# Output projection: its two products per weight tile take 512 and 128 token columns instead of 320 and 320

## The chip, the cores and the metric

The kernel runs on one core of one Trainium2 chip. The metric is the device time of one execution in microseconds (us), the median of three runs. Where single instructions are spoken of, times are in nanoseconds (ns).

## What is computed

One inference step of a one-layer diffusion backbone on 640 tokens of width 1024: 128 context tokens (new requests, cached states zero) and 512 latent tokens (cached states given). Both go through the same weights; only the modulation vectors (from `c_ctx` or `c`) differ. Cut to what matters:

```
x = x + 0.5 * g1 * swiglu(modulate(rms_norm(x, nw[0]), sh1, sc1), ffn1_w13, ffn1_w2)
h = modulate(rms_norm(x, nw[1]), sh2, sc2)
proj = h @ w_in                      # split into retention and HGRN2 inputs and two gates
y_ret = (retention, both directions, head norm, silu gate) @ w_ret_proj
y_hg  = (HGRN2, both directions, head norm, silu gate) @ w_hg_proj
merged = sigmoid(gr) * y_ret + sigmoid(gh) * y_hg
x = x + g2 * (merged @ w_o)          # the output projection: the change is here
x = x + 0.5 * g3 * swiglu(modulate(rms_norm(x, nw[2]), sh3, sc3), ffn2_w13, ffn2_w2)
y = rms_norm(x, final_norm_w)
```

`w_o` is 1024x1024. Its product for all 640 tokens is the stage called "wo" in the kernel.

## The kernel before, in words

**Layout.** Everything is held with features on the 128 partitions and tokens along the free axis: `x`, `h_hi`, `h_lo` are [128, 8, 640] (the last two with two columns more). The 128 context tokens are columns 0 to 127, the latent ones 128 to 639. A product puts a 128x128 tile of weights into the array as the stationary operand and streams token columns past it; the result is [128 output features, columns] in PSUM. A PSUM bank holds 512 f32 columns, and 640 tokens don't fit into one, so `acc[0]` and `acc[1]` have two banks each, and each product is made in two instructions of `HT` = 320 columns, one for each bank (`products`, L397 to L407).

**Precision.** Each f32 operand is split into a high part in the fp32r type and the rest, `w_lo` and `h_lo`. Three products are summed: w_hi x h_hi, w_hi x h_lo, w_lo x h_hi. So one slab of weights (1024 inputs by 128 outputs, 8 tiles) takes 8 x 3 x 2 = 48 matmuls, and each of them loads its 128x128 weights itself (a load on the row "PEld" and a matmul on the row "PE"). The scan stages of the two mixers use plain f32 operands instead, in products of 128 or 256 columns.

**Slabs.** Weights come in a stream of slabs (`PHASES`, L66). SP loads each into one of three `raw` slots (L370), POOL (at places ACT and DVE) splits it into `w_hi` (L378, L388) and `w_lo` (L380, L394), PE multiplies, and two accumulators `acc[0]` and `acc[1]` alternate. A split waits until the slab that used its slot before is done on PE (`slab_done`), and PE waits for the split (`split_done`) and for its accumulator (`evacuated`). All PE instructions stand in one order written out by hand.

**The output projection.** After the last gate slabs ("gend") PE makes 8 slabs "wo" (L2398, L2399), one for each 128 output features, from `h_hi` and `h_lo`, which hold the merged mixer output at this point (L2455 on ACT, L2192 on DVE). The first slab waits tile by tile for the low parts. When a slab is done, DVE adds it to the residual stream, `residual_tile` (L722 to L734), in three pieces: context columns, the rest of bank 0, bank 1; for each x = acc * mod + x. Behind each slab ACT and DVE make the scaled tiles `u_hi` (L745) and `u_lo` (L753) and the squares for norm 3 (L635, L643). These are `tail_stats_act` and `tail_stats_dve` with n = 2.

**What follows.** PE goes straight on with the first slabs of the second feed-forward part, `project_scaled` (L422 to L444), which reads `u_hi` and `u_lo` tile by tile; after tile 4 of its first slab it sums the squares over the partitions with a matrix of ones (`norm_pe`, L654).

`products` and `residual_tile` serve every slab stage; the constant `HT` sets the cut of all of them.

Of the kernel before, what the change touches and what calls it, by code (L numbers as in the profile page):

```python
# [34 lines left out]
P = 128  # L35
D_MODEL = 1024
KT = D_MODEL // P
CTX, LAT = 128, 512
T = CTX + LAT
NT = T // P  # L40
HT = T // 2
D_FF = 2816
RET_HEADS, RET_DK, RET_DV = 4, 128, 256
HG_HEADS, HG_DK, HG_DV = 8, 128, 128
# [162 lines left out]
def build(nc, d):  # L207

    ctx = ExitStack()
    with ctx:  # L210
        def sb(name, shape, dt=F32, scope=ctx):
            return scope.enter_context(nc.sbuf_tensor(name, shape, dt))
# [24 lines left out]
        stage = ExitStack()  # L237
        pair_out = [sb("pair_out", [P, 4, HT], F32, stage)]
        stage.close()
# [14 lines left out]
        stage = ExitStack()  # L254
        t_hi, t_lo = sb("t_hi", [P, 3, KT // 2, HT], F32R, stage), sb("t_lo", [P, 3, KT // 2, HT], F32R, stage)
        ada_raw = sb("ada_raw", [P, ADA_SLOTS, D_MODEL], F32, stage)
# [6 lines left out]
        pair_out = [pair_out[0][:], t_sum]  # L263
        pair_p1 = log_ms[:, 0:HT]
        pair_dump = [t.rearrange("p a n -> p (a n)")[:, 0:D_MODEL] for t in pair_out]
# [57 lines left out]
        acc = [ctx.enter_context(nc.psum_tensor(f"acc{g}", [P, 2, 512], F32)) for g in range(2)]  # L323
        mix = [ctx.enter_context(nc.psum_tensor(f"mix{g}", [P, 2, 512], F32)) for g in range(2)]
        acc_v = [a[:, :, 0:HT] for a in acc]
        mix_v = [m[:, :, 0:HT] for m in mix]
        mix_r = [m[:].rearrange("p b n -> p (b n)") for m in mix]
# [62 lines left out]
        def split_lo_dve(dve, name, p, i):  # L390
# [3 lines left out]
            dve.tensor_tensor(w_lo[:, slot, wide], raw[:, slot, wide], w_hi[:, slot, wide].bitcast(F32),  # L394
                              ALU.subtract).then_inc(split_done, 1)

        def products(pe, name, p, k, src_hi, src_lo, k_tiles=KT, banks=(0, 1)):  # L397

            _, slots, sets, _, _, _ = ST.phase[name]
            s, g = slots[p], sets[p]  # L400
            for n, (w, r) in enumerate(((w_hi, src_hi), (w_hi, src_lo), (w_lo, src_hi))):
                tile = r[k] if isinstance(r, list) else r[:, k, :]
                for b in banks:
                    last = pe.matmul(acc[g][:, b, 0:HT], w[:, s, k * P:(k + 1) * P], tile[:, b * HT:(b + 1) * HT],  # L404
                                     start=(k == 0 and n == 0), stop=(k == k_tiles - 1 and n == 2))
            if k == k_tiles - 1:
                last.then_inc(half_done if banks == (0,) else slab_done, 1)  # L407

        def project(pe, name, p, i, src_hi, src_lo, k_tiles=KT, ks=None, tiles_done=None):

            ks = ks or range(k_tiles)
            if ks[0] == 0:
                pe.wait_ge(split_done, ST.after(name, p, i))
                pe.wait_ge(evacuated[ST.phase[name][2][p]], ST.uses(name, p, i))
            for k in ks:
                if tiles_done:
                    pe.wait_ge(tiles_done[0], tiles_done[1] + k + 1)
                products(pe, name, p, k, src_hi, src_lo, k_tiles)  # L420
# [25 lines left out]
        def tail_halves(pe, name, n, src_hi, src_lo, k_tiles, use):  # L446

            i = KT // 4 - 1
            for p in (2, 3):
                pe.wait_ge(split_done, ST.after(name, p, i))  # L450
                pe.wait_ge(evacuated[ST.phase[name][2][p]], ST.uses(name, p, i))
                for k in range(k_tiles):
                    products(pe, name, p, k, src_hi, src_lo, k_tiles, banks=(0,))
            for p in (2, 3):
                for k in range(k_tiles):
                    products(pe, name, p, k, src_hi, src_lo, k_tiles, banks=(1,))
                    if p == 2 and k == k_tiles // 2:
                        norm_pe(pe, n, 0, use)

        def projected(eng, name, p, i):  # L460
            eng.wait_ge(slab_done, ST.after(name, p, i))
# [146 lines left out]
        def segments(b):  # L608

            return {None: ((0, CTX, 0), (CTX, T, 1)), 0: ((0, CTX, 0), (CTX, HT, 1)), 1: ((HT, T, 1),)}[b]  # L610
# [111 lines left out]
        def residual_tile(dve, name, i, p, part, b=None, n=0):  # L722

            g = ST.phase[name][2][p]
            tile = i * 4 + p
            if b == 0:
                dve.wait_ge(half_done, p - 1)
            else:
                projected(dve, name, p, i)
            for lo, hi, e in {None: ((0, CTX, 0), (CTX, HT, 1), (HT, T, 1))}.get(b) or segments(b):  # L730
                src = acc[g][:, lo // HT, lo % HT:lo % HT + hi - lo]
                last = dve.scalar_tensor_tensor(out=x[:, tile, lo:hi], in0=src, scalar=mod[:, part, tile, e:e + 1],  # L732
                                                in1=x[:, tile, lo:hi], op0=ALU.mult, op1=ALU.add)
            last.then_inc(half_evac if b == 0 else evacuated[g], 1)  # L734

        def residual(dve, name, i, part):

            for p in range(4):
                residual_tile(dve, name, i, p, part)
# [25 lines left out]
        def tail_stats_dve(dve, n, part, use):  # L765

            name = LAST[n]
            z_hi, z_lo = Z_TILES[n]
            dve.wait_ge(z_pad, 2 * n - 1)
            if n == 2:  # L770
                dve.wait_ge(part_lo, 3 * KT)
            dve.tensor_tensor(z_lo[:, :, T:T + 2], mod[:, 3 * n, :, :], z_hi[:, :, T:T + 2].bitcast(F32), ALU.subtract).then_inc(z_pad, 1)
            for k in range(KT):
                residual_tile(dve, name, k // 4, k % 4, part)
                if k:
                    scaled_lo_dve(dve, n, k - 1)
                if k >= 3:
                    square_add(dve, n, k - 1)
            scaled_lo_dve(dve, n, KT - 1)
            dve.wait_ge(split_done, ST.index(Z_NEXT[n], 2, 0) + CREDIT)  # L780
            split_lo_dve(dve, Z_NEXT[n], 2, 0)
            norm_newton_dve(dve, n, None, use)
# [128 lines left out]
        def norm4_dve(dve, use):  # L911

            name = LAST[3]
            dve.wait_ge(split_done, ST.index(LAST_SLABS, 2, 0) + CREDIT)
            for k in range(6):
                residual_tile(dve, name, k // 4, k % 4, G3)
                split_lo_dve(dve, LAST_SLABS, (k + 2) % 4, (k + 2) // 4)
                if k >= 3:
                    square_add(dve, 3, k - 1)
            residual_tile(dve, name, STEP, 2, G3, 0)  # L920
            square_add(dve, 3, 5)
            residual_tile(dve, name, STEP, 3, G3, 0)
            square_add(dve, 3, 6, 0)
            norm_newton_dve(dve, 3, 0, use)
            residual_tile(dve, name, STEP, 2, G3, 1)
            for k in range(2):
                final_dve(dve, k, 0)
            square_add(dve, 3, 6, 1)
            for k in range(2, 4):
                final_dve(dve, k, 0)  # L930
            residual_tile(dve, name, STEP, 3, G3, 1)
            for k in range(4, KT):
                final_dve(dve, k, 0)
            norm_newton_dve(dve, 3, 1, use)
            for k in range(KT):
                final_dve(dve, k, 1)
# [520 lines left out]
        def u_base(f, c):  # L1457
            return (f - 1) * (D_FF // P) + sum(FF_CHUNKS[:c])

# [1066 lines left out]
def _tiles(w):  # L2526

    kt, n = w.shape[0] // P, w.shape[1] // P
    return w.reshape(kt, P, n, P).transpose(2, 1, 0, 3).reshape(n, P, kt * P)
# [13 lines left out]
def _up(w13, c):  # L2543
    t = _tiles(w13)
    n = D_FF // P
    lo = sum(FF_CHUNKS[:c])
# [69 lines left out]
```

## Time and profile before

| | |
|---|---|
| median of 3 runs | 1879.44 us (1878.75 to 1880.7) |
| profiled execution, span from first to last instruction | 1881.5 us |
| PE (matmul) busy | 1846.2 us, 98% |
| DVE, ACT, POOL busy | 1339.3, 713.4, 393.9 us |
| mean granted clock of TensorE | 0.996 of full speed |

The profile gives no time of the profiled execution other than its span. PE and PEld are the two halves of TensorE: matmuls and weight loads, which overlap. The recorded lengths of matmuls overlap too, since they are pipelined: a stream is read from the distance between starts, or from a stage's length divided by its count, and not from a recorded length. Granted clock 1.00 is 2.4 GHz and 0.50 is 1.2 GHz.

### The profile page before, as it was taken

Reading aid. Unit: us, or ns where it says so; the run is one execution under the profiler, and the core shown is the slowest. Engines: PE = TensorE matmul, PEld = TensorE weight load, DVE = VectorE, ACT = ScalarE, POOL = GpSimd, SP = SyncE. Lnnn points to the kernel's source line nnn. Section 1 sums busy time; section 2 is a strip of 40 time slices with the busy share of each in tenths; the row PEclk is TensorE's granted clock in tenths of the full one; section 3 lists DMA queues with packets and bytes.
Section 4 is the critical chain, followed back from the end, with each engine's and each line's share of the span. In section 5 each row is a group of like instructions: output and inputs, shape, how many; then the busy total and the mean of one; then the engine's idle time right before and its main releaser. Section 6 shows DMA issues by size and latency. Waiting matters only on the chain.

```text
span 1881.5 us, 32203 instructions
## 1 busy us (share of the span) xinstructions
PE 1846.2 (98%) x12564; PEld 1809.8 (96%) x12564; DVE 1339.3 (71%) x2110; ACT 713.4 (38%) x1089; POOL 393.9 (21%) x210
## 2 busy tenths in 40 slices
PE   6999999999999999999999999999999999999997
PEld 1999999999999999999999999999999999999997
DVE  5778999985698888888854444654748778836855
ACT  3224442442376666666542224000124144403432
POOL 0450010005200000000043333555542610050010
PEclk9999999999999999999999999999999999999999
DMA  7333225221221111112142221333321422221311
GB/s 309 119 128 129 85 98 200 81 89 58 79 73 57 52 49 61 50 59 72 62 138 82 96 76 46 136 132 125 133 68 68 142 104 84 98 74 74 124 45 68
DMA packets 50455, 179.73 MB, mean 96 GB/s; under 512 B 6960, under 2 KB 11696, under 8 KB 45872
## 3 DMA queue, kind: packets, MB, share of 16 engines
q1 hardware_dynamic: 43776, 168.88, 25.9%
q10 hardware_dynamic: 6576, 9.43, 1.7%
q8 instruction: 71, 1.16, 0.3%
q14 instruction: 32, 0.26, 0.0%
HBM read 170.94 MB, written 4.72 MB: 93 GB/s over the span
## 4 chain that ended last, share of the span: by engine, by line
PE 92%; DVE 3%; ACT 3%; issue 1%; DMA 1%; ACTq 0%; SPq 0%; DVEq 0%
PE acc L404 57%; PE acc L1178 12%; PE mix L1178 9%; PE mix L1830 4%; PE acc L437 3%; PE mix L507 1%; ACT x_norm L1382 1%; PE mix L1862 1%; PE mix L2149 1%; PE mix L1849 1%; PE mix L2133 1%; DMA ada_head<-ada_scale_dram 1%; PE mix L1857 0%; PE mix L2144 0%; PE mix L654 0%
## 5 line engine op out<-in xcount | busy, mean ns | idle before, releaser
L378 POOL TENSOR_SCALAR w_hi<-raw 128x1024 fp32r<-128x1024 f32 x103 | 125.8, 1222 | 1410.0 <-PE acc L404 797.2
L404 PE MATMUL acc<-h_hi,w_hi 128*128 128x320 f32 x1664 | 394.9, 319 | 7.5 <-DVE h_lo L712 4.4
L404 PE MATMUL acc<-h_hi,w_lo 128*128 128x320 f32 x1664 | 382.4, 311 | 0.0
L404 PE MATMUL acc<-h_lo,w_hi 128*128 128x320 f32 x1664 | 382.2, 311 | 0.0
L404 PEld LDWEIGHTS acc<-h_hi,w_hi 128*128 128x128 f32 x1664 | 277.9, 190 | 11.7 <-issue 5.2
L404 PEld LDWEIGHTS acc<-h_hi,w_lo 128*128 128x128 f32 x1664 | 281.8, 190 | 0.0
L404 PEld LDWEIGHTS acc<-h_lo,w_hi 128*128 128x128 f32 x1664 | 281.6, 190 | 0.0
L380 POOL TENSOR_TENSOR w_lo<-raw,w_hi 128x1024 fp32r<-128x1024 f32 x103 | 269.2, 2614 | 8.6
L404 PE MATMUL acc<-u_hi,w_hi 128*128 128x320 f32 x704 | 163.8, 310 | 1.9 <-DVE w_lo L394 1.0
L404 PE MATMUL acc<-u_hi,w_lo 128*128 128x320 f32 x704 | 163.5, 310 | 0.0
L404 PE MATMUL acc<-u_lo,w_hi 128*128 128x320 f32 x704 | 163.4, 310 | 0.0
L732 DVE SCALAR_TENSOR_TENSOR x<-acc,mod,x 128x128 f32<-128x128 f32 (+1 forms) x168 | 63.7, 433 | 120.2 <-PE acc L404 120.1
L1158 ACT ACTIVATE w_hi<-pair_sum 128x512 fp32r<-128x512 f32 x128 | 80.3, 632 | 150.2 <-DVE pair_sum L1144 59.7
L404 PEld LDWEIGHTS acc<-u_hi,w_hi 128*128 128x128 f32 x704 | 118.8, 188 | 4.0 <-DVE w_lo L394 2.0
L1178 PE MATMUL mix<-h_lo,w_hi 128*128 128x320 f32 x384 | 119.1, 310 | 0.0
L1178 PE MATMUL mix<-h_hi,w_lo 128*128 128x320 f32 x384 | 119.0, 310 | 0.0
L404 PEld LDWEIGHTS acc<-u_hi,w_lo 128*128 128x128 f32 x704 | 118.9, 189 | 0.0
L404 PEld LDWEIGHTS acc<-u_lo,w_hi 128*128 128x128 f32 x704 | 118.7, 188 | 0.1
L1178 PE MATMUL mix<-h_hi,w_hi 128*128 128x320 f32 x384 | 118.8, 309 | 0.0
L1178 PE MATMUL acc<-t_hi,w_hi 128*128 128x320 f32 x384 | 118.8, 309 | 0.0
L1178 PE MATMUL acc<-t_hi,w_lo 128*128 128x320 f32 x384 | 118.6, 309 | 0.0
L1178 PE MATMUL acc<-t_lo,w_hi 128*128 128x320 f32 x384 | 118.5, 309 | 0.0
(314 smaller groups left out, 3613.3 us busy)
## 6 DMA issues: line engine op xcount, KB each, us to landing
raw<-w_dram SPq DMA_DIRECT2D x176, 512.0 KB, 3.8
pair_raw<-wp_dram SPq DMA_DIRECT2D x32, 1024.0 KB, 4.9
ada_raw<-ada_dram SPq DMA_DIRECT2D x56, 512.0 KB, 4.4
ada_head<-ada_scale_dram SPq DMA_DIRECT2D x8, 512.0 KB, 15.2
ada_head<-ada_shift_dram SPq DMA_DIRECT2D x8, 512.0 KB, 15.2
x<-x_dram SPq DMA_DIRECT2D x2, 1280.0 KB, 9.1
ret_swap<-pre ACTq DMA_DIRECT2D x32, 80.0 KB, 4.2
y_dram<-x SPq DMA_DIRECT2D x16, 160.0 KB, 1.9
```

The source lines that it names most:

```text
L378: pool.tensor_scalar(w_hi[:, slot, :], raw[:, slot, :], 1.0, 1.0, ALU.mult, ALU.mult).then_inc(hi_done, 1)
L380: pool.tensor_tensor(w_lo[:, slot, :], raw[:, slot, :], w_hi[:, slot, :].bitcast(F32), ALU.subtract).then_inc(split_done, 1)
L404: last = pe.matmul(acc[g][:, b, 0:HT], w[:, s, k * P:(k + 1) * P], tile[:, b * HT:(b + 1) * HT], start=(k == 0 and n == 0), stop=(k == k_t ...
L437: last = pe.matmul(acc[g][:, b, 0:wide], w[:, s, k * P:(k + 1) * P], r[:, k, b * HT:b * HT + wide], start=(k == 0 and m == 0), stop=(k == ...
L507: last = pe.matmul(head_out[SC1][0:2, b, :], c_col[:, k, :], ada_head[:, KT + k, b * 512:(b + 1) * 512], start=(k == 0), stop=(k == KT - 1))
L732: last = dve.scalar_tensor_tensor(out=x[:, tile, lo:hi], in0=src, scalar=mod[:, part, tile, e:e + 1], in1=x[:, tile, lo:hi], op0=ALU.mult, ...
L1158: act.activation(w_hi[:, slot, lo:lo + HALF_W], pair_weight(j, kind), ACT.Copy).then_inc(pair_hi, 1)
L1178: last = pe.matmul(bank, w[:, slot, cols], t[:, k, :], start=(k == 0 and n == 0), stop=(k == HALF_K - 1 and n == 2))
L1382: last = act.activation(x_norm[:, tile, lo:hi], x_norm[:, tile, lo:hi], ACT.Identity, bias=mod[:, 6 * f - 6, tile, e:e + 1])
L1830: last = pe.matmul(mix_r[g][:, cols], ks[:, cols], qs[:, cols], start=True, stop=True)
L1849: last = pe.matmul(mix[w][:, 1, j * P:(j + 1) * P], k_tok[:, w, j, :], v_tok[:, c, :], start=True, stop=True)
L1862: last = pe.matmul(mix_r[0][:, cols], st, q_lev[:, (LEVELS + w) % 2, cols], start=False, stop=(w == 1))
```

## The change

The stage "wo" alone gets another cut: columns 0 to 511 go into bank 0 and columns 512 to 639 into bank 1. All other stages keep 320 and 320. The pieces of the residual addition follow: (0, 128), (128, 512), (512, 640) in "wo", as before elsewhere. The numbers of instructions, loads, waits and semaphore increments are the same.

```diff
+WIDE = 512
...
+        def column_cut(name):
+
+            return WIDE if name == "wo" else HT
+
         def products(pe, name, p, k, src_hi, src_lo, k_tiles=KT, banks=(0, 1)):
...
                 tile = r[k] if isinstance(r, list) else r[:, k, :]
+                cut = column_cut(name)
                 for b in banks:
-                    last = pe.matmul(acc[g][:, b, 0:HT], w[:, s, k * P:(k + 1) * P], tile[:, b * HT:(b + 1) * HT],
+                    lo, hi = ((0, cut), (cut, T))[b]
+                    last = pe.matmul(acc[g][:, b, 0:hi - lo], w[:, s, k * P:(k + 1) * P], tile[:, lo:hi],
                                      start=(k == 0 and n == 0), stop=(k == k_tiles - 1 and n == 2))
...
-            for lo, hi, e in {None: ((0, CTX, 0), (CTX, HT, 1), (HT, T, 1))}.get(b) or segments(b):
-                src = acc[g][:, lo // HT, lo % HT:lo % HT + hi - lo]
+            cut = column_cut(name)
+            for lo, hi, e in {None: ((0, CTX, 0), (CTX, cut, 1), (cut, T, 1))}.get(b) or segments(b):
+                src = acc[g][:, lo // cut, lo % cut:lo % cut + hi - lo]
                 last = dve.scalar_tensor_tensor(out=x[:, tile, lo:hi], in0=src, scalar=mod[:, part, tile, e:e + 1],
                                                 in1=x[:, tile, lo:hi], op0=ALU.mult, op1=ALU.add)
```

## Rows read from the trace of the kernel before

**Rows 1.** The profile's page: busy time of the engines, and TensorE's granted clock

```profile
PE 1846.2 (98%) x12564; PEld 1809.8 (96%) x12564; DVE 1339.3 (71%) x2110; ACT 713.4 (38%) x1089; POOL 393.9 (21%) x210
...
PEclk9999999999999999999999999999999999999999
```

**Rows 2.** Chain that ended last, 1368 to 1440 us: start, length (us), what

```profile
1367.92 56.76 PE acc L404 x384
1424.68 4.43 PE acc L437 x30
1429.11 3.23 PE mix L654 x12
```

**Rows 3.** Stretches 1368:1396 and 1396:1424, busy us of PE, PEld, DVE, ACT, POOL, clock, DMA

```profile
1368.00:1396.00 28.00, 28.00 (x192) 28.00 (x191) 12.22 (x17) 7.06 (x12) 15.25 (x8) 1.00 0.24 76
1396.00:1424.00 28.00, 28.00 (x192) 28.00 (x191) 17.26 (x24) 6.58 (x12) 15.54 (x8) 1.00 0.21 75
```

**Rows 4.** Line L404 from 1367.7 to 1424.7: ns min/median/max, and who waited for it

```profile
L404 PEld LDWEIGHTS acc<-h_hi,w_lo x128: 187/188/192, 1368.2 to 1424.2; 128*128 128x128 f32 x128
L404 PE MATMUL acc<-h_hi,w_lo x128: 302/310/314, 1368.3 to 1424.4; 128*128 128x320 f32 x128
...
  POOL w_hi L378: 32.3, 5
  DVE x L732: 26.3, 8
```

**Rows 5.** Timeline of PE, 380 to 381 us: start us, length us

```profile
380.00 0.31 PE L1178 MATMUL mix<-h_hi,w_hi 128*128 128x320 f32 x1
380.15 0.31 PE L1178 MATMUL mix<-h_lo,w_hi 128*128 128x320 f32 x1
380.29 0.31 PE L1178 MATMUL mix<-h_hi,w_lo 128*128 128x320 f32 x1
```

**Rows 6.** Timeline of PEld, same stretch

```profile
380.15 0.19 PEld L1178 LDWEIGHTS mix<-h_hi,w_lo 128*128 128x128 f32 x1
380.30 0.19 PEld L1178 LDWEIGHTS mix<-h_hi,w_hi 128*128 128x128 f32 x1
```

**Rows 7.** Timeline of PE from 46 us, and that stretch's busy times and clock

```profile
46.65 0.73 PE L404 MATMUL acc<-h_lo,w_hi 128*128 128x320 f32 x2
47.18 0.73 PE L404 MATMUL acc<-h_hi,w_lo 128*128 128x320 f32 x2
...
46.65:49.85 3.20, 3.20 (x13) 3.20 (x13) 0.50 1.02 408
```

**Rows 8.** f32 products of 256 columns and transposes, timeline of PE

```profile
979.99 3.19 PE L2133 MATMUL mix<-ret_v,ret_ktok 128*128 128x256 f32 x14
...
931.97 1.03 PE L1841 MATMUL mix<-ident,hg_klev 128*128 128x128 f32 x8
```

**Rows 9.** f32 products of 128 columns: timeline, then ns min/median/max of L1830

```profile
928.85 0.61 PE L1830 MATMUL mix<-hg_qlev,hg_klev 128*128 128x128 f32 x4
...
L1830 PEld LDWEIGHTS mix<-hg_qlev,hg_klev x560: 186/192/192, 543.5 to 929.1; 128*128 128x128 f32 x187
L1830 PE MATMUL mix<-hg_qlev,hg_klev x560: 270/275/372, 543.5 to 929.2; 128*128 128x128 f32 x187
...
L1830 PE MATMUL mix<-hg_q,hg_ksum x80: 270/275/295, 538.2 to 903.6; 128*128 128x128 f32 x80
```

**Rows 10.** Loads and products of other lines, ns min/median/max

```profile
L1841 PEld LDWEIGHTS mix<-ident,hg_klev x64: 138/140/143, 569.1 to 932.6; 128*128 128x128 f32 x64
L1841 PE MATMUL mix<-ident,hg_klev x64: 270/272/273, 569.2 to 932.7; 128*128 128x128 f32 x64
...
L2133 PE MATMUL mix<-ret_v,ret_ktok x64: 377/379/382, 980.0 to 1146.5; 128*128 128x256 f32 x64
```

**Rows 11.** Timeline of DVE behind the last slab, 1424 to 1431 us, and of PE

```profile
1424.72 1.13 DVE L732 SCALAR_TENSOR_TENSOR x<-acc,mod,x 128x128 f32<-128x128 f32 x3 [4.30 <-PE acc L404]
1425.77 3.20 DVE L753 SCALAR_TENSOR_TENSOR u_lo<-x,mod,u_hi 128x128 fp32r<-128x128 f32 x2
1428.89 0.82 DVE L643 TENSOR_TENSOR sq_sum<-sq_sum,square 128x640 f32<-128x640 f32 x1
...
1428.95 2.32 PE L654 MATMUL mix<-sq_sum,ones 128*128 128x320 f32 x8
```

**Rows 12.** Timeline: the last merged tile on DVE, then a pair of POOL's splits

```profile
1370.66 2.14 DVE L2192 TENSOR_TENSOR h_lo<-sig_buf,h_hi 128x640 fp32r<-128x640 f32 x1 [0.81 <-ACT h_hi L2455]
...
1382.32 1.05 POOL L378 TENSOR_SCALAR w_hi<-raw 128x1024 fp32r<-128x1024 f32 x1 [6.11 <-PE acc L404]
1383.45 2.42 POOL L380 TENSOR_TENSOR w_lo<-raw,w_hi 128x1024 fp32r<-128x1024 f32 x1
```

## The prediction, made before the changed kernel was run

> **What bounds the kernel now.** I read the busy times first: PE is busy 98% of the span at full clock [rows 1]. Then the chain that ended last, over the stage: it is PE alone, 384 products in 56.76 us, then the next stage at once [rows 2]. The stretches confirm it: 192 products in 28 us twice, clock 1.00, while DVE, ACT and POOL are partly idle [rows 3]. The line view gives the reverse of a wait: PE waits for nobody, DVE and POOL wait for PE [rows 4]. So in this stage the time is the distance between two products, 56.76 us / 384 = 147.8 ns, and nothing else. A change to that distance moves the end of the kernel by the same amount.
>
> **What makes the 147.8 ns.** At 2.4 GHz 320 columns take 133.3 ns, which leaves 14.5 ns. At half clock the same product takes (47.18 - 46.65) / 2 = 265 ns [rows 7], which is 320 / 1.2 = 267 within the rows' rounding: there nothing is left over. So columns set the distance, plus a small surcharge at full clock. f32 products of 256 columns stand (3.19 - 0.379) / 13 = 216 ns apart [rows 8, 10]; that is two clocks a column, 213.3, and 2.9 ns. Only the fp32r products, one clock a column, pay the larger surcharge.
>
> Then the weights. In the one-by-one timeline each product's load starts together with the product ahead of it (380.15 with 380.15, 380.30 with 380.29) and never earlier [rows 5, 6]. It is one load ahead, no more. At 320 columns the load has 147.8 ns of cover. **How long must it have?** The nearest row is the f32 product of 128 columns: records (0.61 - 0.275) / 3 = 112 ns apart, each with its own load of 192 ns recorded length [rows 9]. Transposes stream the same two clocks a column with loads of 140 ns, and stand (1.03 - 0.272) / 7 = 108 ns apart [rows 8, 10]. The fp32r load is recorded with 188 ns [rows 4], so it is of the f32 kind. 112 ns is therefore the shortest distance at which such a load has been seen to keep up. That it is also its limit is my inference: the f32 pair with the long load is a few ns slower than the one with the short load.
>
> The Trainium skill ("TensorE: Matmul & The Clock Gate", LDWEIGHTS) gives a load as its columns over 1.2 GHz, whatever the matmul: 107 ns for 128 columns. With its gap of N / 2.4 + 2.5 ns an estimate by that page is 216 + 107 against 2 x 136 ns for a pair, 51 ns more, or 9.8 us over the stage. By the load rule the rows' 112 ns agree, while its 136 ns for 320 columns doesn't hold here (147.8).
>
> **The change part by part.** Nothing is added or removed: 192 pairs of 320 + 320 become 192 pairs of 512 + 128. A pair costs 2 x 147.8 = 295.6 ns now.
>
> The 512-column product. Columns alone are 213.3 ns. Lower bound: with the 2.6 ns or so that the f32 streams pay, 216 ns. If the whole surcharge is fixed: 213.3 + 14.5 = 228 ns. Upper bound: all in proportion, 147.8 x 1.6 = 236.5 ns. I take 2.6 ns fixed and the rest in proportion, (147.8 - 2.6) x 1.6 + 2.6 = 235 ns, because the f32 rows show so small a fixed part.
>
> The 128-column product. Columns alone are 53.3 ns, and under it the next pair's load must come in. Lower bound 56 ns (the load doesn't matter). Upper bound 147.8 ns: no stream of fp32r products at full clock is seen shorter. I take 112 ns, the row with the same load.
>
> Sum: 235 + 112 = 347 ns, 51.4 ns more than 295.6; times 192 is **+9.9 us**. With the low 512 and 112: 328, +32.4 ns, +6.2 us. With both upper bounds: 384.3, +88.7 ns, +17.0 us.
>
> The residual addition. Three DVE instructions over 640 columns before and after, 1.13 us [rows 11]; the pieces are 128, 384, 128 instead of 128, 192, 320. I cost it at nothing: DVE was idle 26.3 us in 8 waits for PE [rows 4]. Only behind the last slab is cover thin: the square sum ends at 1429.71, and PE needs it at its fifth ones-product, about 1428.95 + 4 x 0.269 = 1430.03 [rows 11]. I bound it at -0.1 to +0.3 us.
>
> Waits and queues. None is added. The first slab needs the last merged tile's low part, there at 1372.80 [rows 12], at tile 7, about 1367.9 + 7 x 0.887 = 1374.1 now and 1375.2 with the slower pairs: more cover. POOL's split starts when a slab ends and is done 3.5 us later [rows 12], under a slab of 7.1 us on PE; with 8.3 us it has more. Slower PE makes none of these late. SP's loads run ahead behind the same semaphores. After the stage everything starts later by the sum, in the same order, so nothing gives the time back.
>
> **Against which time.** The profiled span is 1881.5 us, 0.1% over the median of 1879.44. The stage's 56.76 us would differ by 0.06 us at that ratio, so I add the sum to the median: 1879.4 + 9.9 = **1889.3 us**.
>
> **Rivals.**
> **A, the short product falls to the f32 rate.** Not one fp32r product of fewer than 320 columns is in the trace; all short ones are f32. Those of L1830 are 5 tiles x 8 rounds x 8 heads = 320 products and have 560 + 80 = 640 records [rows 9], so one costs 2 x 112 = 224 ns. If a short fp32r product is handled the same way, a pair costs 235 + 224 = 459 ns, +163 ns, +31.4 us: 1910.8 us. For it: nothing seen excludes it. Against it: the clock count of the 320-column ones is one a column, and nothing shows that it depends on their number. Chance 0.13.
> **B, columns are all that counts.** The load hides under 53 ns, or is brought in earlier under the 512, and the surcharge stays: the pair keeps its 640 columns and 295.6 ns. 1879.4 us. Against it stand rows 5 and 6: the load starts with the product ahead. Chance 0.06.
> **C, faster.** As B, and the 12 ns above the f32 streams' surcharge are what a load costs a product that it runs beside, and vanish once loads are spread otherwise. Place: the switch from each product to the next. Price: (216 + 56) - 295.6 = -23.6 ns a pair, -4.5 us, 1874.9 us. It decides if the load of the long product starts ahead of the short one. Chance 0.04. The same page of the Trainium skill (architectural detail, and the back-to-back gap) says that a matmul can begin before its load completes, and gives 81 and 131 ns for sustained products of 128 and 512 columns. By these figures the estimate would be 16 us less; the 147.8 ns at 320 columns, more than both, speaks against using them here.
> **D, partly hidden.** The load keeps up at less than 112 ns, some 70 to 100, for instance as the product starts before the whole load is in: +2 to +7 us. Chance 0.07, half of it within 0.2%.
>
> **How the numbers follow.** The forecast (load bound under the short product, +6.2 to +17.0 us) has 0.70, A 0.13, B 0.06, C 0.04, D 0.07. 0.2% is 3.8 us, about what a measurement of this kernel can tell from no change. Faster: C, 0.04. Same: B and half of D, 0.09. Slower: forecast, A, half of D, 0.87. The range runs from just under B, 1879.0, to the upper end of the forecast, 1896.4; it leaves out A and C, 0.17. The forecast's own range is 1885.6 to 1896.4.
>
> **What would show it.** Right: the stage lasts 66.6 us instead of 56.76; starts alternate at 235 and 112 ns; the load of a long product starts with the short one and the long one starts as that load is through; spans ahead of and behind the stage unchanged. 512 at 228 or 216 ns would correct the surcharge alone. A would show two records for a short product, or some 220 ns after each. B and C would show starts under 70 ns after the short one. A new idle time of PE before L654 or L437 would make my "nothing gives or takes" wrong, and so would a clock under 1.00 in the stage.

## The result, and the profile after

| | before | after |
|---|---|---|
| median | 1879.97 us (4 runs, 1878.75 to 1880.7) | 1890.13 us (4 runs, 1889.61 to 1890.8) |
| ratio | | 1.005, 95% interval 1.0038 to 1.0062 |
| profiled execution: span | 1881.5 us | 1888.2 us (its own time: 1889.97) |
| output projection, time per product | 147.8 ns | 172.4 ns |

The change makes the kernel 10.2 us slower by these medians, 7.1 to 11.7 us by the interval. The forecast was 9.9 us and 1889.3 us.

The chain that ended last, from 1368 to 1440 us, in the changed kernel (its lines stand 7 or 8 further down: L411 is L404 of before, L661 is L654, L740 is L732):

```profile
1367.90 63.44 PE acc L411 x368
1431.35 4.49 PE acc L444 x30
1435.84 3.23 PE mix L661 x12
```

It is PE alone, as in [rows 2], and the next two pieces take nearly the same time (4.49 us for 4.43, 3.23 for 3.23). 63.44 / 368 is 172.4 ns a product where it was 147.8; over 384 products that is 66.2 us against 56.8, **9.4 us more**. Two stretches of 28 us in the stage (busy us of PE, PEld, DVE, ACT, POOL, then clock and DMA), which answer to [rows 3]:

```profile
1366.00:1394.00 28.00, 28.00 (x165) 24.46 (x164) 11.49 (x17) 7.07 (x12) 14.59 (x8) 1.00 0.23 75
1394.00:1422.00 28.00, 28.00 (x165) 24.45 (x164) 14.46 (x18) 4.93 (x9) 14.59 (x8) 1.00 0.20 65
```

165 products instead of 192 in the same time, at clock 1.00. PE still counts as 100% busy: its recorded lengths overlap, so the busy share can't show the loss. It is the load row that has come to 24.5 us: the loads come in pairs, with a hole between. The timeline shows them one by one, first PE, then PEld. A row with x2 is two records; its length runs from the first start to the last end:

```profile
1389.82 0.50 PE L411 MATMUL acc<-h_hi,w_hi 128*128 128x512 f32 x2
1390.16 0.51 PE L411 MATMUL acc<-h_lo,w_hi 128*128 128x512 f32 x2
1390.50 0.50 PE L411 MATMUL acc<-h_hi,w_lo 128*128 128x512 f32 x2
```

```profile
1390.10 0.30 PEld L411 LDWEIGHTS acc<-h_lo,w_hi 128*128 128x128 f32 x2
1390.45 0.30 PEld L411 LDWEIGHTS acc<-h_hi,w_lo 128*128 128x128 f32 x2
1390.79 0.30 PEld L411 LDWEIGHTS acc<-h_hi,w_hi 128*128 128x128 f32 x2
```

Each row of PE is a long product and the short one behind it, and they repeat every 0.345 us. The short product starts at 1390.10: the row of 1389.82 ends at 1390.32, and a short product is recorded with 0.22 us. Of each pair of loads (190 ns each as recorded) the first, for the long product, starts at 1390.10 too; the second starts 0.30 - 0.19 = 0.11 us later. Between 1390.10 and 1390.21 the array streams 128 columns, worth some 60 ns by an estimate from the products of 320 and 512 columns (below), and for the rest of the 0.11 us the next product waits for its weights. That is the loss; that the load makes it is what the experiments test.

The line view of the stage, for [rows 4]: DVE's and POOL's waits for PE grew, and PE has no idle time.

```profile
L411 PEld LDWEIGHTS acc<-h_lo,w_hi x128: 187/191/192, 1365.3 to 1430.5; 128*128 128x128 f32 x128
...
  POOL w_hi L379: 41.8, 5
  DVE x L740: 35.7, 8
```

The difference of the profiled spans is 6.7 us, not 9.4. The missing 2.7 us lie ahead of the stage, in the execution of before. Its first product of the stage starts at 1367.76 us, that of the changed kernel at 1365.03:

```profile
1367.76 0.45 PE L404 MATMUL acc<-h_hi,w_hi 128*128 128x320 f32 x2
```

```profile
1365.03 0.45 PE L411 MATMUL acc<-h_hi,w_hi 128*128 128x512 f32 x2
```

The stage ends 1431.35 - 1424.68 = 6.7 us later, as much as the kernel. Of the 2.7 us the execution of before has lost 0.3 by 955 us, and the rest between 955 and 985. Its stretch from 965 to 985 us, and the same of the changed kernel:

```profile
965.00:985.00 20.00, 17.79 (x107) 17.13 (x106) 13.12 (x28) 7.50 (x19) 6.90 (x4) 0.91 0.31 87
```

```profile
965.00:985.00 20.00, 18.73 (x123) 18.07 (x122) 15.12 (x32) 7.54 (x16) 6.92 (x4) 1.00 0.43 124
```

The execution of before had more PE idle time here and a granted clock of 0.91, the changed one 1.00. PE's longest wait in it, and the same wait in the changed kernel:

```profile
971.28 0.56 PE L404 MATMUL acc<-h_hi,w_hi 128*128 128x320 f32 x2 [2.21 <-ACT pre L1966]
```

```profile
970.04 0.56 PE L411 MATMUL acc<-h_hi,w_hi 128*128 128x320 f32 x2 [1.27 <-ACT pre L1974]
```

The wait is 0.9 us longer, and from 972.0 to 975.4 us the granted clock of before is 0.50, which costs another 1.5 us. No instruction of this stretch is touched by the change. Of the eleven executions profiled beside that of before, only two show the lower clock here (those of `long_only` and `short_only`, below, whose instructions up to this point are the same), so it comes and goes from one execution to the next.

### The profile page after: what moved, and what is told of

Read it like the earlier page. It is cut to its first block, busy times and chain, and to the rows that moved or that the text cites. A ratio compares the mean times of both kernels' runs of the same rounds, so it can differ in the third digit from the quotient of the medians.

```text
span 1888.2 us, 32203 instructions
## 1 busy us (share of the span) xinstructions
PE 1853.7 (98%) x12564; PEld 1809.3 (96%) x12564; DVE 1337.6 (71%) x2110; ACT 713.4 (38%) x1089; POOL 394.1 (21%) x210
## 4 chain that ended last, share of the span: by engine, by line
PE 92%; DVE 3%; ACT 3%; issue 1%; DMA 1%; ACTq 0%; SPq 0%; DVEq 0%
PE acc L411 57%; PE acc L1186 12%; PE mix L1186 9%; PE mix L1838 4%; PE acc L444 3%; PE mix L514 1%; ACT x_norm L1390 1%; PE mix L1870 1%; PE mix L2157 1%; PE mix L1857 1%; PE mix L2141 1%; DMA ada_head<-ada_scale_dram 1%; PE mix L1865 0%; PE mix L2152 0%; PE mix L661 0%
## 5 line engine op out<-in xcount | busy, mean ns | idle before, releaser
L411 PE MATMUL acc<-h_hi,w_hi 128*128 128x320 f32 (+2 forms) x1664 | 397.4, 320 | 6.6 <-DVE h_lo L719 4.4
L411 PE MATMUL acc<-h_hi,w_lo 128*128 128x320 f32 (+2 forms) x1664 | 385.0, 312 | 0.0
L411 PE MATMUL acc<-h_lo,w_hi 128*128 128x320 f32 (+2 forms) x1664 | 384.8, 312 | 0.0
L411 PEld LDWEIGHTS acc<-h_hi,w_hi 128*128 128x128 f32 x1664 | 275.2, 190 | 13.5 <-issue 5.2
L411 PEld LDWEIGHTS acc<-h_hi,w_lo 128*128 128x128 f32 x1664 | 278.8, 189 | 2.8
L411 PEld LDWEIGHTS acc<-h_lo,w_hi 128*128 128x128 f32 x1664 | 278.7, 190 | 2.8
L411 PE MATMUL acc<-u_hi,w_hi 128*128 128x320 f32 x704 | 163.8, 310 | 1.9 <-DVE w_lo L395 1.0
L411 PE MATMUL acc<-u_hi,w_lo 128*128 128x320 f32 x704 | 163.5, 310 | 0.0
L411 PE MATMUL acc<-u_lo,w_hi 128*128 128x320 f32 x704 | 163.4, 310 | 0.0
L740 DVE SCALAR_TENSOR_TENSOR x<-acc,mod,x 128x128 f32<-128x128 f32 (+1 forms) x168 | 63.6, 433 | 129.8 <-PE acc L411 129.7
L411 PEld LDWEIGHTS acc<-u_hi,w_hi 128*128 128x128 f32 x704 | 118.8, 188 | 4.0 <-DVE w_lo L395 2.0
L411 PEld LDWEIGHTS acc<-u_hi,w_lo 128*128 128x128 f32 x704 | 118.9, 189 | 0.0
L411 PEld LDWEIGHTS acc<-u_lo,w_hi 128*128 128x128 f32 x704 | 118.7, 188 | 0.1
```

What stands on the lines that cost most here:

```text
L411: last = pe.matmul(acc[g][:, b, 0:hi - lo], w[:, s, k * P:(k + 1) * P], tile[:, lo:hi], start=(k == 0 and n == 0), stop=(k == k_tiles - 1 ...
```

## The experiments

**Theory.** The load of the next product's weights starts when the product ahead starts and takes about 110 ns, and the next product can't stream before its weights are in. So behind a product shorter than 110 ns the next one is held. **Rivals.** Any uneven cut costs; the long product is slow in itself; short fp32r products run at the f32 rate; a long product stalls behind a short one for a reason other than its load.

**1. Other cuts.** One number is changed, in `WIDE = 512`: 384, 400, 448 or 480. The cuts at 400 and 480 were run last, behind all the other experiments.

> The changed kernel with the cut at 384 instead of 512, so products of 384 and 256 columns. Theory (a product can't be closer to the next than its weight load allows, about 112 ns, and otherwise costs its columns): 256 columns take some 119 ns, more than 112, so nothing is exposed; the pair stays at 295.6 ns, the stage at 56.8 us, the median within 0.5 us of the kernel before, 1880.0. Rival (every uneven cut costs, in proportion to the difference of the two widths: 128 of the 384 of the change): +16.5 ns a pair, +3.2 us. Rival (the first bank's product is slow once it is over 320 columns): a part of the 9.5 us appears here too.

> Cut at 448: products of 448 and 192 columns. Load theory: 192 columns take 90 ns by columns and are held at 112, 448 take 206: 318 ns a pair, +22 ns, stage 61.0 us, +4.3 us. Rival (cost in proportion to the difference of the widths, 256 of 384): +33 ns, +6.3 us. Rival (only products of 128 columns are slow): +0.

> Cut at 400: products of 400 and 240 columns. From the runs so far a product costs 0.45 ns a column and 3.8 ns, unless the load of the next holds it at about 111 ns: 240 columns come to 111.8 ns, the edge. Theory: pair 184 + 112 = 296 ns, stage 56.8 us, as before. Rival (the cost sets in gradually as the short product gets shorter, from 256 columns on): a stage between 57.5 and 59 us.

> Cut at 480: products of 480 and 160 columns. Theory: 160 columns come to 76 ns and are held at 111, 480 come to 220: 331 ns a pair, stage 63.5 us, half way between the cut at 448 (60.8) and the change (66.2). The loads lie 111 and 220 ns apart; the short product is recorded as started 220 + 35 ns after the long one, and the long one 76 ns after the short.

The chain that ended last, from 1368 us to the stage's end (start, length, count of products); first 384:

```profile
1367.97 53.48 PE acc L411 x361
```

then 400:

```profile
1367.84 54.21 PE acc L411 x366
```

then 448:

```profile
1367.93 58.97 PE acc L411 x372
```

and 480:

```profile
1367.94 59.45 PE acc L411 x360
```

| columns | ns per pair (twice length / count) | stage, us (x 192) | over before |
|---|---|---|---|
| 320 + 320 | 295.6 | 56.8 | |
| 384 + 256 | 296.3 | 56.9 | +0.1 |
| 400 + 240 | 296.2 | 56.9 | +0.1 |
| 448 + 192 | 317.0 | 60.9 | +4.1 |
| 480 + 160 | 330.3 | 63.4 | +6.7 |
| 512 + 128 | 344.8 | 66.2 | +9.4 |

Medians: cut 384 1880.33 us against 1880.32 for before (ratio 1.0001, 0.9992 to 1.001); cut 448 1884.4 us (1.0023, 1.0013 to 1.0032). The cuts at 400 and 480 have one execution each, 1880.59 and 1886.0 us, and the kernel before took 1882.96 us in the only one beside them, so there the stage's length has to carry the reading. With a short product of 256 or 240 columns an uneven cut costs nothing; with 192 it costs 4.1 us. From 448 on each column moved from the short to the long product costs nearly the same: 13.3 ns in the pair for the 32 columns to 480 and 14.5 ns for the next 32, 0.43 ns each on average. Drawn on to the left, that line meets the 296 ns of the free cuts at 400 + 240; no cut between 400 and 448 was run. The rivals "every uneven cut" (it wanted +3.2 us at 384, +6.3 us at 448) and "gradually" (57.5 us or more at 400) fall, and so does "only products of 128 columns are slow" (+0 at 448). A held product costs a constant while the long one pays for its columns. In cut 480 the short product is put down as started 254 ns after the long one and the long one 75 ns after the short (medians over the stage), where 255 and 76 were expected; experiment 2 shows why these are not the 220 and 111 ns of the two products. Its loads stand 0.11 and 0.22 us apart, as expected.

**2. Only the long products, only the short ones, and another order.** The first two leave one of the two banks out of the loop:

```diff
-                for b in banks:
+                for b in (banks[:1] if name == "wo" else banks):     # long_only
+                for b in (banks[1:] if name == "wo" else banks):     # short_only
```

`short_only` also adds only columns 512 to 639 to the residual. `grouped` swaps the loops over terms and banks in this stage:

```diff
+            order = [(n, b) for b in banks for n in range(3)] if name == "wo" else [(n, b) for n in range(3) for b in banks]
```

> The output projection without its 128-column products: columns 512 to 639 are not computed in this stage. 192 products of 512 columns remain, each with a load that has over 200 ns of cover. Load theory: the long product then stands at its own column time, 235 ns if the surcharge at 320 columns is in proportion to the columns (stage 45.1 us), 228 ns if it is fixed (43.8 us), and not at the 284 ns that lie between a long and the next short start in the changed kernel. Rival (the long product is slow in itself): 284 ns, 54.5 us.

The timeline of PE in this kernel, one product a row:

```profile
1389.84 0.39 PE L411 MATMUL acc<-h_hi,w_hi 128*128 128x512 f32 x1
1390.07 0.39 PE L411 MATMUL acc<-h_lo,w_hi 128*128 128x512 f32 x1
1390.30 0.39 PE L411 MATMUL acc<-h_hi,w_lo 128*128 128x512 f32 x1
```

and its chain:

```profile
1372.30 39.99 PE acc L411 x171
```

39.99 / 171 = 233.9 ns. The long product isn't slow in itself, and nearly all of its surcharge goes by the column: 147.8 ns at 320 and 233.9 at 512 give 0.45 ns a column and 4 ns, where a fixed surcharge wanted 228 at 512. Two widths make this line and can't test it; at 128 columns it gives some 62 ns, and `f64_512` below shows 0.06 us.

> The same 512 and 128 columns, but per tile the three long products come first and then the three short ones, so that of three short products two are followed by a short one and one by a long one. Load theory: short behind short stands at 112 ns, long behind long at about 235 ns, and the sum of a tile, 3 x (235 + 112) = 1041 ns, is that of the alternating order: stage as in the changed kernel, 66.2 us. Rival (the loss is a stall of the long product behind a short one, once per such switch): one switch in place of three, the stage falls to some 60 us.

Its timeline of PE, a tile's three long and three short products, and the next long one:

```profile
1389.65 0.45 PE L413 MATMUL acc<-h_hi,w_hi 128*128 128x512 f32 x1
1389.93 0.39 PE L413 MATMUL acc<-h_lo,w_hi 128*128 128x512 f32 x1
1390.17 0.40 PE L413 MATMUL acc<-h_hi,w_lo 128*128 128x512 f32 x1
1390.40 0.22 PE L413 MATMUL acc<-h_hi,w_hi 128*128 128x128 f32 x1
1390.46 0.27 PE L413 MATMUL acc<-h_lo,w_hi 128*128 128x128 f32 x1
1390.57 0.27 PE L413 MATMUL acc<-h_hi,w_lo 128*128 128x128 f32 x1
1390.68 0.44 PE L413 MATMUL acc<-h_hi,w_hi 128*128 128x512 f32 x1
```

The sum of a tile is 1390.68 - 1389.65 = 1.03 us, as three alternating pairs (1.035). The stage is as long as the changed kernel's (66.0 us by its chain), 1889.79 us in one run. With one switch from short to long in place of three nothing is won, so the loss isn't a matter of that switch. The starts also show how the loss is recorded: 0.06 us behind the first short product the second is put down as started, and it is this second one that is then longer (0.27 instead of 0.22) and has the next at 0.11. So a product whose weights aren't in yet appears as started and long, not as late. The long product behind the last short one is the same: 0.45 instead of 0.39, and 0.28 to the next in place of 0.23.

> The output projection without its 512-column products: columns 0 to 511 are neither computed nor added. Within a slab 24 short products follow each other. Load theory: 110 to 112 ns between starts, twice their 61 ns of columns. Rival A (short fp32r products run at the f32 rate): some 220 ns. Rival (loads are hidden, the stall belongs to the long product): 61 ns. A slab is over in 2.7 us, so PE will wait for POOL's splits between slabs; the stage's length says nothing here.

In its first slab the starts lie 0.11 us apart, as the load theory said:

```profile
1367.84 0.27 PE L411 MATMUL acc<-h_hi,w_hi 128*128 128x128 f32 x1
1367.95 0.28 PE L411 MATMUL acc<-h_lo,w_hi 128*128 128x128 f32 x1
1368.06 0.27 PE L411 MATMUL acc<-h_hi,w_lo 128*128 128x128 f32 x1
1368.17 0.27 PE L411 MATMUL acc<-h_hi,w_hi 128*128 128x128 f32 x1
```

Three stretches of the same kernel, the first slab and two later ones (busy us and counts of the engines, clock, DMA):

```profile
1367.20:1369.60 2.40, 2.40 (x23) 2.33 (x21) 1.77 (x2) 0.27 (x1) 1.94 (x2) 1.00 0.00 0
1372.30:1377.00 4.70, 4.70 (x23) 4.70 (x23) 1.16 (x2) 1.65 (x3) 3.15 (x2) 0.50 0.68 223
1390.00:1408.00 18.00, 18.00 (x86) 18.00 (x86) 17.31 (x14) 5.49 (x10) 14.14 (x7) 0.50 0.32 117
```

After PE's wait of 2.57 us for the last merged tile the granted clock is 0.50 and stays there through the stage, and the distance is 213 ns (4.70 us hold 22 distances). Read alone that looks like rival A, which wanted 220 ns. It isn't: rival A speaks of full clock, and there the distance is 111 ns. But it tells something about the load. By its columns a short product would take 128 / 320 of the 265 ns of [rows 7], 106 ns, at half clock; it is held at 213, and the load's record has grown from 0.19 to 0.33 us:

```profile
1390.12 0.33 PEld L411 LDWEIGHTS acc<-h_hi,w_hi 128*128 128x128 f32 x1
```

So the load takes about twice as long at half clock, too.

**3. Half the load, same columns.** 64 output features of each 128 are loaded, computed and added; the other 64 are left out. `f64_512` keeps the cut of the change, `f64_320` has `WIDE = HT`.

```diff
+                rows = P // 2 if name == "wo" else P
...
-                    last = pe.matmul(acc[g][:, b, 0:hi - lo], w[:, s, k * P:(k + 1) * P], tile[:, lo:hi],
+                    last = pe.matmul(acc[g][0:rows, b, 0:hi - lo], w[:, s, k * P:k * P + rows], tile[:, lo:hi],
```

> The changed kernel with half the weight columns in each product of the output projection: 64 output features of each 128 are computed and added, the other 64 are left out. The streamed columns stay 512 and 128 in fp32r; only the load is halved, to some 55 ns by its columns. Load theory: the load fits under the short product (about 61 ns by columns), so the exposed part vanishes: the pair falls from 345 to about 296 ns, the stage from 66.2 to 56.9 us, and no start of a long product is followed by 284 ns. Rival (a long product behind a short one stalls for another reason, such as switching PSUM banks or the short product's write-back): 345 ns and 66.2 us as before the halving.

> The same halved weight columns with the cut at 320 and 320 (64 output features of each 128 left out again). Load theory: no change against the kernel before, 147.8 ns a product, 56.8 us; beside f64_512 the two cuts then cost the same. If the surcharge over the columns (14.5 ns at 320) is made by the load that runs beside a product, it halves: 141 ns, 54.1 us; if it goes by the columns, it stays.

A load of `f64_512` in the line view, its timeline (PE, PEld), and its chain:

```profile
L412 PEld LDWEIGHTS acc<-h_hi,w_lo x126: 133/135/138, 1366.0 to 1420.7; 128*64 128x64 f32 x126
```

```profile
1389.82 0.47 PE L412 MATMUL acc<-h_hi,w_lo 128*64 128x512 f32 x2
1390.12 0.46 PE L412 MATMUL acc<-h_hi,w_hi 128*64 128x512 f32 x2
```

```profile
1390.06 0.20 PEld L412 LDWEIGHTS acc<-h_hi,w_hi 128*64 128x64 f32 x2
1390.36 0.20 PEld L412 LDWEIGHTS acc<-h_lo,w_hi 128*64 128x64 f32 x2
```

```profile
1367.93 54.16 PE acc L412 x368
```

The chain of `f64_320`:

```profile
1367.89 53.15 PE acc L412 x363
```

The load's record is 135 ns in place of 190, 55 ns less for 64 columns fewer. The two loads of a pair now stand 0.20 - 0.135 = 0.065 us apart, and the pair repeats every 0.30 us. The stage takes 147.2 x 384 = 56.5 us with the uneven cut and 146.4 x 384 = 56.2 us with the even one: **the 9.4 us shrink to 0.3 us**, with the streamed columns and the banks as in the change. (Half of the output partitions are not written, and this pair of kernels can't separate that from the load. That it is the load is argued from its own row, where record and distance both shrank.) The medians agree within their spread, 1879.29 and 1879.85 us. The surcharge at 320 columns fell from 14.5 to 13.1 ns only, where half of it was to go if the load beside a product made it. So most of it is not made by that load.

**4. The change once more.**

> The changed kernel once more, for a narrower interval. The stage should take 66.2 us again, 9.4 us more than 56.75; the difference of the medians should be 9.4 us within 1 us, ratio 1.0045 to 1.0055. If the 10.2 us of the first comparison hold something beyond the stage, the difference stays over 10 us.

1889.99 us (5 runs) against 1880.99 us, ratio 1.0042 (1.0029 to 1.0056), 9.0 us. The stage takes 66.2 us again, from 1365.4 to 1431.6 us. The difference of the medians is within the 1 us expected, while the ratio of 1.0042 lies just under the expected 1.0045 to 1.0055; its interval, 5.5 to 10.5 us, reaches into that range. The first comparison's 10.2 us and this 9.0 us stand around the stage's 9.4 us; nothing beyond the stage is needed.

## Why the prediction was right

- **What bounds.** Right. The stage is a stream of products with nothing else on the chain, before and after, and the stage's 9.4 us reach the end whole.
- **The sum.** 347 ns a pair was forecast, 344.8 measured. The 512-column product: forecast 235 ns, measured 233.9 by itself. The 128-column one: forecast 112 ns, and 344.8 - 233.9 = 110.9 is left for it. The stage: 66.6 us forecast, 66.2 measured; +9.9 against +9.4 us. The two choices of the sum both held: the surcharge in proportion to the columns (the fixed part is 4 ns and not 2.6), and the f32 row of 112 ns as the limit of the load and not only the distance of that stream. The second was in part luck: at two clocks a column and 2.6 ns that stream would stand 109 ns apart under a much shorter load, too, so the row couldn't tell the load's limit. What it allowed was anything up to 112 ns.
- **The load rule.** The rule cited of the Trainium skill ("TensorE: Matmul & The Clock Gate", LDWEIGHTS), 107 ns for 128 columns, agrees with the 111 ns at full clock. "Whatever the matmul" was how I put it; the page gives it as columns over 1.2 GHz, and at granted clock 0.50 the trace has 213 ns, so it doesn't hold at both clocks.
- **What the starts would show.** Wrong in the record, right in the sum. I expected 235 ns behind a long product and 112 behind a short one; the sum stands, but the product behind a short one is put down as started after some 60 ns and carries the wait inside. "Starts under 70 ns after the short one" was named as the sign of rivals B and C, and would have misled: the sign to read is the distance of the loads, or the length of a pair. In the load row the forecast's two distances are there: 0.11 us from 1390.10 to 1390.21, and 0.24 us from there to the next pair at 1390.45.
- **The residual addition.** Costed at nothing, and so it is. Behind a slab it takes 1.13 us again, with pieces of 128, 384 and 128:

```profile
1373.47 1.13 DVE L740 SCALAR_TENSOR_TENSOR x<-acc,mod,x 128x128 f32<-128x128 f32 x3 [2.50 <-PE acc L411]
```

- **Against which time.** The step was loose. I took the span of 1881.5 us as 0.1% over the median and scaled by that. A span is about 1.8 us shorter than its execution's time (1888.2 and 1889.97), so the profiled execution was some 3 us long, and 2.4 us of that were lost in one place, around 972 us, and not spread. It cost nothing here, since the terms came from the stage.
- **The rivals.** A (f32 rate) fell with `short_only` at full clock; B (columns alone) and C (faster) with the change itself; D (a load of 70 to 100 ns) with cut 448, where 192 columns, some 90 ns, still cost 317.0 - 206 = 111 ns in the pair (206 and 90 are estimates by the 0.45 ns a column and 4 ns above).

## What to carry to other kernels

When every product loads its own weights, a cut of the streamed columns is free only while each piece streams for at least as long as the next load takes. Here, with fp32r operands and loads of 128 weight columns (111 ns), pieces of 240 columns were free and pieces of 192 were not. A shorter piece costs its load, and the columns that it gave to its neighbour are paid on top. Look at the distance between loads, not at the busy share of PE, which says 100% in both kernels.

## What the runs showed that I had not expected

- A product that waits for its weights is recorded as started and as longer (0.45 us instead of 0.39 for 512 columns), not as late.
- fp32r products pay 0.45 ns a column at full clock where the clock alone gives 0.417: 147.8 ns at 320 and 233.9 at 512. Halving the load takes off only 1.4 ns at 320 columns. What makes the rest was not found.
- The load of 128 weight columns goes with the granted clock: 111 ns from start to start at 1.00, 213 ns at 0.50. And the stream of load-bound short products stayed at 0.50 for the rest of its stage, some 36 us with PE busy all along, after one wait of 2.57 us.
